# One row of the modulation gate made by a single product of a ones matrix with the summed rows

## What was changed

The bias of the gate is now laid into partition 0 of the cleared gate part of `acc_ada` by GpSimd (`gate_start`), and VectorE adds every row to it. TensorE then multiplies a ones matrix with `acc_ada` itself, which sums over the partitions and spreads the result in one step. `g_post` is loaded as a row that all partitions hold (512 KB written for each layer) into `xn[:, 0]`, and VectorE multiplies the evicted gate row by it (`scale_gate`). The column sums of the gate, their bias and product on VectorE and the diagonal on ScalarE go.

```diff
+G_ROWS = [18, 31]
...
-        diag = xn[:, 0, :]
+        g_row = xn[:, 0, :]
...
@@ the queue of loads (SyncE)
+                    if r in G_ROWS:
+                        l = G_ROWS.index(r)
+                        sp.wait_ge(turned, 4 + 2 * l)
+                        sp.dma_start(g_row, a["g_post"][l].partition_broadcast(P)).then_inc(g_landed, 16)
...
@@ GpSimd
+            def gate_start(l):
+
+                if l:
+                    pool.wait_ge(gate_ps, l)
+                step(nc.gpsimd.memset(acc_ada[:, 2 * D:3 * D], 0.0))
+                pool.dma_start(acc_ada[0:1, 2 * D:3 * D], a["b_ada"][l:l + 1, 2 * D:3 * D]).then_inc(gate_base, 16)
+
+            gate_start(0)
...
             count_windows()
+            gate_start(1)
...
@@ ScalarE
-            def gate_diag(l):
-
-                act.wait_ge(gate_col_ready, l + 1)
-                for kt in range(KD):
-                    ins = nc.scalar.activation(diag[:, kt * P:(kt + 1) * P], ident[:, :], ACT.Copy,
-                                               scale=gate_col[:, kt:kt + 1])
-                ins.then_inc(gdiag_ready, 1)
...
             evict_cols(2, 0)
-            gate_diag(0)
             split_to(b0 + 5)
...
-                    act.wait_ge(diag_ready, 3)
+                    act.wait_ge(diag_ready, 1)
...
-                    if n == 7:
-                        gate_diag(l)
...
@@ VectorE
-            def add_row(dst, v, kt):
-
-                if kt == 0:
+            def add_row(dst, v, kt, fresh=True):
+
+                if kt == 0 and fresh:
                     return nc.vector.tensor_scalar(dst, v, cact[:, 0:1], None, ALU.mult)
...
-                    if l == 1 and c == 0:
-                        dve.wait_ge(mod_ps, 1)
+                    dve.wait_ge(gate_base, 16 * (l + 1))
                     dst = acc_ada[:, 2 * D:3 * D]
-                    step(add_row(dst, raw[:, r % RAW, 0:D], 2 * c))
+                    step(add_row(dst, raw[:, r % RAW, 0:D], 2 * c, False))
...
-                    step(nc.vector.tensor_tensor(mod[:, 16:24], acc[:, 4, 16:24],
-                                                 colB[:, 24 * l + 16:24 * l + 24], ALU.add))
-                    nc.vector.tensor_tensor(gate_col[:, :], mod[:, 16:24],
-                                            colA[:, A_GPOST + 8 * l:A_GPOST + 8 * l + 8], ALU.mult)\
-                      .then_inc(gate_col_ready, 1)
...
+            def scale_gate(l):
+
+                dve.wait_ge(gate_sb, l + 1)
+                dve.wait_ge(g_landed, 16 * (l + 1))
+                step(nc.vector.tensor_tensor(gate_row, gate_row, g_row, ALU.mult))
...
                 for c in OUT1_ORDER[:3 if l else 2]:
                     stream_to(w_at[("out1", l, c)] + LEAD)
+                scale_gate(l)
...
-                dve.wait_ge(gate_sb, l + 1)
...
@@ TensorE
-                pe.wait_ge(gdiag_ready, l + 1)
+                pe.wait_ge(ada_ready, 2 * l + 1)
                 for nh in range(2):
-                    ins = nc.tensor.matmul(acc[:, 4 + nh, :], ones[:, :], diag[:, nh * 512:(nh + 1) * 512],
-                                           start=True, stop=True)
+                    ins = nc.tensor.matmul(acc[:, 4 + nh, :], ones[:, :],
+                                           acc_ada[:, 2 * D + nh * 512:2 * D + (nh + 1) * 512], start=True, stop=True)
...
             pe.wait_ge(u_ready, TT)
-            sum_modulation(0, 1)
...
-                    if n == 6:
-                        sum_modulation(l, 1)
```

More of the change, by code:

```diff
@@ L174, in two_blocks_kernel @@
         shift1 = sb("shift1", [P, 2, KD])
-        gate_col = sb("gate_col", [P, KD])
         gq = sb("gq", [P, 2])
@@ L265, in two_blocks_kernel @@
         gate_ps = sem("gate_ps")
+        gate_base = sem("gate_base")
+        g_landed = sem("g_landed")
         gate_sb = sem("gate_sb")
@@ L301, in two_blocks_kernel @@
         y_high = sem("y_high")
-        gate_col_ready = sem("gate_col_ready")
-        gdiag_ready = sem("gdiag_ready")
         tap_ready = sem("tap_ready")
@@ L1523, in side @@
                         dst = acc_ada[:, 2 * D:3 * D]
-                        step(add_row(dst, side_raw[i % 2][:, 0:D], 2 * c))
+                        dve.wait_ge(gate_base, 16 * (l + 1))
+                        step(add_row(dst, side_raw[i % 2][:, 0:D], 2 * c, False))
                         add_row(dst, side_raw[i % 2][:, D:2 * D], 2 * c + 1).then_inc(side_done, 1)
@@ L1755, in _, with modulation @@
             dve.sem_inc(colsd_ready, 1)
[L1757 to L1767, removed]
-                    step(nc.vector.tensor_tensor(mod[:, 16:24], acc[:, 4, 16:24],
-                                                 colB[:, 24 * l + 16:24 * l + 24], ALU.add))
-                    nc.vector.tensor_tensor(gate_col[:, :], mod[:, 16:24],
-                                            colA[:, A_GPOST + 8 * l:A_GPOST + 8 * l + 8], ALU.mult)\
-                      .then_inc(gate_col_ready, 1)
-                    dve.sem_inc(diag_ready, 2)
+            def modulation(l):
+                dve.wait_ge(mod_ps, 1)
+                step(nc.vector.tensor_tensor(mod[:, 0:16], acc[:, 3, 0:16], colB[:, 24 * l:24 * l + 16], ALU.add))
+                step(nc.vector.tensor_copy(shift1[:, l, :], mod[:, 0:8]))
+                step(nc.vector.scalar_tensor_tensor(out=gain1[:, l, :], in0=mod[:, 8:16], scalar=1.0,
+                                                    in1=colA[:, A_GPRE + 8 * l:A_GPRE + 8 * l + 8], op0=ALU.add,
+                                                    op1=ALU.mult))
+                dve.sem_inc(diag_ready, 1)
+            def scale_gate(l):
+                dve.wait_ge(gate_sb, l + 1)
+                dve.wait_ge(g_landed, 16 * (l + 1))
+                step(nc.vector.tensor_tensor(gate_row, gate_row, g_row, ALU.mult))
             def y_low(l, k):
@@ L1823, in _ @@
                     stream_to(b0 + 4)
-                    modulation(0, 1)
                     lambda_parts()
@@ L1858, in _ @@
                     if n == 7:
-                        modulation(l, 1)
                         convolve(l)
@@ L1888, in _ @@
                         normalise(0, 4)
-                        modulation(1, 0)
+                        modulation(1)
                     dve.wait_ge(rs_ready, n_rs)
@@ L2599, in spread_gate, with sum_modulation @@
             def spread_gate(l):
-                pe.wait_ge(gdiag_ready, l + 1)
+                pe.wait_ge(ada_ready, 2 * l + 1)
                 for nh in range(2):
-                    ins = nc.tensor.matmul(acc[:, 4 + nh, :], ones[:, :], diag[:, nh * 512:(nh + 1) * 512],
-                                           start=True, stop=True)
+                    ins = nc.tensor.matmul(acc[:, 4 + nh, :], ones[:, :],
+                                           acc_ada[:, 2 * D + nh * 512:2 * D + (nh + 1) * 512], start=True, stop=True)
                 ins.then_inc(gate_ps, 1)
[L2607 to L2612, removed]
+            def sum_modulation():
+                pe.wait_ge(ada_ready, 2)
+                for j in range(16):
+                    ins = nc.tensor.matmul(acc[:, 3, j:j + 1], acc_ada[:, j * P:(j + 1) * P], ones[:, 0:1],
                                            start=True, stop=True)
@@ L2714, in _ @@
                 if l == 0:
-                    sum_modulation(1, 0)
+                    sum_modulation()
             def ffn(q, n_s):
```

## What the kernel has to compute

```python
c_act = jax.nn.silu(c)                                   # (1, 1024)
for l in range(2):
    mod = c_act @ w_ada[l] + b_ada[l]                    # (1, 3072)
    shift, scale, gate = jnp.split(mod, 3, axis=-1)
    h = rms_norm(x, g_pre[l]) * (1.0 + scale[:, None, :]) + shift[:, None, :]
    proj = h @ w_in[l]
...
    y = jnp.concatenate([y_a, y_p], axis=-1) @ w_out[l]
    x = x + gate[:, None, :] * rms_norm(y, g_post[l])
```

## The kernel as it stood

| what | value |
|---|---|
| time, median of three runs | 1283.18 us (1282.92 to 1283.85) |
| span of the profiled execution | 1278.9 us |
| TensorE busy | 1245.7 us, 97% |
| VectorE busy | 892.5 us, 70% |
| ScalarE busy | 646.7 us, 51% |
| share of the chain that ended last | TensorE 86%, VectorE 6%, DMA 4%, ScalarE 2% |
| DMA in the first three of 40 slices | 340, 340, 347 GB/s |

### Profiler output for the unedited kernel

The page is one execution under the profiler, slowest core; times in us unless marked ns, Lnnn a source line. Parts: engine busy times, 40 slices in busy tenths (PEclk is TensorE's granted clock), DMA queues, the critical chain, the costliest instruction groups (busy, mean ns, idle before and its releaser), DMA issues.

```text
span 1278.9 us, 19534 instructions
## 1 busy us (share of the span) xinstructions
PE 1245.7 (97%) x7706; PEld 1107.8 (87%) x7706; DVE 892.5 (70%) x967; ACT 646.7 (51%) x838; POOL 164.7 (13%) x216
## 2 busy tenths in 40 slices
PE   6988999999999999989999999999999999999998
PEld 5886899888888899978988888888889998988887
DVE  6879666676666767987766667666667787766665
ACT  5535545554444456864544444444446675644442
POOL 6210100088200120000100002000001221200000
PEclk8999899999999999999999999999999999999999
DMA  9996495455555362324555554655554444456551
GB/s 340 340 347 233 130 323 182 141 199 184 184 189 197 120 216 67 127 72 132 197 184 182 193 195 141 223 198 197 180 185 163 148 148 155 152 188 197 197 197 66
DMA packets 169345, 236.89 MB, mean 185 GB/s; under 512 B 5332, under 2 KB 148864, under 8 KB 168256
## 3 DMA queue, kind: packets, MB, share of 16 engines
q1 hardware_dynamic: 168128, 234.57, 54.5%
q0 software_dynamic: 752, 0.86, 0.3%
q10 hardware_dynamic: 400, 0.56, 0.1%
HBM read 234.92 MB, written 1.05 MB: 185 GB/s over the span
## 4 chain that ended last, share of the span: by engine, by line
PE 86%; DVE 6%; DMA 4%; ACT 2%; POOL 1%; issue 1%; SPq 0%; ACTq 0%; DVEq 0%; POOLq 0%
PE acc L2425 23%; PE acc L2427 12%; PE acc L2461 5%; PE acc L2462 5%; PE acc L2463 5%; PE acc L2443 4%; PE acc L2444 3%; PE acc L2445 3%; DMA region<-in_w_ada_dram 2%; DVE region L1494 2%; DMA raw<-in_w_in_dram 2%; PE acc L2479 2%; PE acc L2962 2%; PE acc L2481 2%; PE acc L2480 2%; PE acc L2375 2%
## 5 line engine op out<-in xcount | busy, mean ns | idle before, releaser
L1487 DVE TENSOR_TENSOR wlo<-raw,whi 128x2048 fp32r<-128x2048 f32 (+1 forms) x201 | 454.1, 2261 | 186.1 <-ACT whi L798 184.6
L798 ACT ACTIVATE whi<-raw 128x2048 fp32r<-128x2048 f32 (+1 forms) x201 | 378.5, 1886 | 179.9 <-PE acc L2463 113.2
L2425 PE MATMUL acc<-hT,whi 128*128 128x512 f32 x1280 | 320.2, 392 | 0.5 <-ACTq L879 0.5
L2425 PEld LDWEIGHTS acc<-hT,whi 128*128 128x128 f32 x1280 | 232.4, 189 | 43.9 <-issue 0.7
L2427 PEld LDWEIGHTS acc<-hT,wlo 128*128 128x128 f32 x1280 | 174.7, 190 | 12.5
L2427 PE MATMUL acc<-hT,wlo 128*128 128x256 f32 x1280 | 178.5, 282 | 0.0
L2461 PE MATMUL acc<-whi,sT_hi 128*128 128x512 f32 x320 | 126.0, 394 | 3.9 <-DVE wlo L1487 2.0
L2462 PE MATMUL acc<-wlo,sT_hi 128*128 128x512 f32 x320 | 125.7, 393 | 0.0
L2463 PE MATMUL acc<-whi,sT_lo 128*128 128x512 f32 x320 | 125.1, 391 | 0.0
L2443 PE MATMUL acc<-whi,hT 128*128 128x256 f32 x416 | 120.2, 289 | 1.1 <-DVE hT L1577 1.1
L2444 PE MATMUL acc<-wlo,hT 128*128 128x256 f32 x416 | 117.6, 283 | 0.0
(11 more groups left out here) (366 smaller groups left out, 1952.7 us busy)
## 6 DMA issues: line engine op xcount, KB each, us to landing
raw<-in_ffn_w_in_dram SPq DMA_DIRECT2D x88, 1024.0 KB, 5.1
raw<-in_ffn_w_out_dram SPq DMA_DIRECT2D x44, 1024.0 KB, 4.9
raw<-in_w_in_dram SPq DMA_DIRECT2D x18, 1024.0 KB, 6.4
raw<-in_diff_w_in_dram SPq DMA_DIRECT2D x12, 1024.0 KB, 5.3
raw<-in_nsa_w_in_dram SPq DMA_DIRECT2D x10, 1024.0 KB, 5.1
proj<-in_w_ada_dram SPq DMA_DIRECT2D x16, 512.0 KB, 8.7
raw<-in_w_out_dram SPq DMA_DIRECT2D x8, 1024.0 KB, 5.1
raw<-in_w_in_dram SPq DMA_DIRECT2D x8, 768.0 KB, 9.8
```

Source lines behind the costliest of these rows:

```text
L798: nc.scalar.activation(whi[:, w % SPL, 0:n], raw[:, r % RAW, 0:n], ACT.Copy).then_inc(hi_ready, 1)
L1487: nc.vector.tensor_tensor(wlo[:, w % SPL, 0:n], raw[:, r % RAW, 0:n], whi_f[:, w % SPL, 0:n], ALU.subtract).then_inc(raw_done, 1)
L2425: nc.tensor.matmul(o, hi[:, kt, cs], hT[:, :, kt, :], start=kt == 0, stop=False)
```

## Timing with the edit

The edit hardly moved the run time (-0.28%).

The changed kernel takes 1280.02 us, the median of 18 runs (1278.81 to 1283.9); the kernel before took 1283.71 us in the 18 runs measured beside it (1281.19 to 1291.68). The ratio is 0.9972 with a 95% interval from 0.9959 to 0.9986, so the change makes the kernel 0.28% faster, 3.7 us by the medians. Five of the 18 runs of the kernel before lie between 1289 and 1292 us and none of the changed kernel's above 1284 us; the lowest times are only 2.4 us apart.

A forecast was written before the change was run, and what follows sets the result against it. VectorE, waiting once for ScalarE's weight copy, was taken to bound the first layer, and TensorE the second. 1283.18 - 1.35 - 1.68 = 1280.15 us; predicted 1280.2 us, from 1278.6 to 1282.3.

The forecast's parts named there:

- The second layer's column sums: Second layer, 150 to 240 us, where TensorE is the chain: taking the gate's sums off TensorE saves 1.68 us.
- The diagonal on ScalarE: First layer: eight ScalarE products (2.14 us on the chain) go, the weight copy starts at landing, VectorE's idle 1.35 us is won.
- The first layer's column sums: First layer on TensorE: removing them is worth nothing, since TensorE waits 1.87 us for a weight chunk soon after.
- The added work: Row multiplies of about 1.22 us mostly fall into idle time, 512 KB row loads into queues with room; nothing charged.
- The way to a slower kernel: Both row multiplies (2.5 us) and loads (about 1.5 us each) join the chain, only 1.68 us won: 1287.0 us; slower 0.05.

## Review

### Why the prediction was right in its total and wrong in one term

The forecast was 1280.2 us, and 1280.02 us was measured, against 1283.71 us before. That the two agree to 0.2 us is partly luck: 3.03 us were to be saved, from 1283.18 us, and the medians differ by 3.69 us. The main cause is that the gate's work between its row sums and its spreading product has left the two engines that were waited for. With the column sums of both layers on TensorE, the first layer's diagonal on ScalarE and two small products on VectorE put back, unused, the changed kernel took 1283.58 us, 3.56 us more, and no less than the kernel before (1283.71 us beside the changed kernel, 1282.76 us beside this one). Four of its eleven executions took over 1290 us; without them its median is 1282.63 us, 2.6 us more, and 2.6 us is also what the traces give for the two layers.

**The second layer's column sums, forecast at 1.68 us: right.** TensorE works there without a pause, so sixteen one-column products cost their own length. The stretch from the first layer's end to the second's is 1.76 us shorter (112.05 to 110.29 us). Over ten traces it is 111.9 us on average with the sums and 110.0 us without. In timed runs they cost 1.36 us when put back alone, which lies within the intervals, and 2.49 us in a pair of kernels timed side by side.

**The diagonal on ScalarE, forecast at VectorE's idle 1.35 us: the place was right, the size of the term was not.** The forecast took one execution's idle time for what every execution would win. In the two profiled executions the weight copy now starts when its chunk has landed (95.52 us instead of 96.69), VectorE no longer waits, and it passes the place in 5.23 instead of 6.88 us, 1.65 us less. Of these, 0.3 us belong to a term that the forecast left out: the bias and the product with `g_post` have gone from VectorE as well. Two things take from that. First, the landing moves: in six traces in which no diagonal stood before the copy, the copy started anywhere from 95.20 to 97.50 us, and VectorE then waited 0.00, 0.00, 0.31, 0.68, 1.35 and 1.77 us, 0.7 us on average, where the diagonal at its old place always made it wait 1.35 to 1.43 us. So about half of the 1.35 us is to be had, and with the two small products 1.0 us on average.

Second, in the two executions with the earliest copy, 0.95 us went back to TensorE's clock: it waited 3.61 us for a weight chunk, was granted 0.50 of its clock from 120 to 125 us, its products came every 0.43 instead of 0.23 us, and the first layer ended 39.00 us after the copy instead of 38.05 us. The changed kernel's profiled execution had also come to the place 0.51 us late, behind a load, so that VectorE was 1.14 us ahead of the kernel before and the end of the layer only 0.21 us. Over the six traces the first layer is 0.7 us shorter on average from that place on. That the clock took the win back is read from these traces. Four unused products in that wait did keep the clock at 1.00 and TensorE waited for VectorE again (1.53 us), but the kernel was not faster (1280.81 us), as its chunk landed later and time was lost elsewhere. Put back at its old place alone, the diagonal made the kernel 1.76 us slower (1281.78 us), more than the traces explain, in a measurement whose interval is about 1.6 us to either side.

The Trainium skill, in "TensorE: Matmul & The Clock Gate", Part 1, says that the gate knows only a half and a full rate, and that how many products run at the lower one differs from run to run. The traces agree: spacings of 0.43 and 0.23 us, and behind two waits of nearly the same length (3.61 and 3.60 us) a granted clock of 0.50 in one kernel and 0.66 in another over the same five microseconds.

**The first layer's column sums, forecast at nothing because TensorE waits behind them: right in the trace, not settled by the timed runs.** With them gone, TensorE's wait near 94 us grew from 1.87 to 3.27 us. With them put back alone the wait was 1.83 us and nothing behind it came later than in the changed kernel, in a quick execution. The median was 1280.86 us, 0.84 us more; by the ratios to the kernel before beside each (0.9991 and 0.9972) it was 2.4 us, with intervals that just overlap. A cost of these sums that the trace does not show is therefore not ruled out.

**The added work, forecast as free: right.** The row multiplies last 1.22 us each, as long as the product of the same size in the kernel before. The first fills idle time (6.05 us remain); the second stands ahead of the last gated halves, which close up behind it, and the transposes after them keep their whole 1.97 us. The way to a slower kernel that was named, both multiplies and both loads on the chain, did not happen: the 512 KB rows landed 5.9 and 8.0 us after they were issued, at 109.5 and 176.4 us, and VectorE used them at 128.5 and 240.9 us.

**What stays open.** The two first profiles differ by 1.3 us and the medians by 3.7 us. The profiled executions of the kernel before (spans 1278.9 and 1279.8 us) are among its quickest, while the changed kernel's is a typical one. Also, the changed kernel's profiled execution lost 0.76 us of its lead between 245 and 600 us, with granted clocks of 0.87 and 0.79 from 555 to 565 us, where the kernel before had 1.00. Part of the difference of the medians lies in executions of 1289 us and more: 21 of 108 with all the old work in place, 1 of 88 with some or all of it gone. Where the clock is on record for them, it averaged 0.984 to 0.987 over the span. Why they come with the old work, and where they lose their time, no trace shows, nor what an ordinary execution of the kernel before does in its other two microseconds. How the win divides between the layers is known from traces: 1.9 us for the second on average, and about 0.7 us for the first.

### What to carry to other kernels

Where one engine has no idle time over a whole stage, even products one column wide cost their length; count them there at full price. Where the same engine waits soon after, the trace here shows them hidden. An idle time that ends with a copy is worth only what lies between the end of the removed work and the landing of the copy's data, and one trace shows that landing once: give such a term a range. An engine that comes earlier to a wait can wait longer in one piece; if its clock is lower behind that wait, the loss has to be taken off the win. A median moves with its rare long executions, so their number should be read beside it.

### What the runs showed of the hardware

- The start of the same weight copy, released by the landing of a 1 MB load in a stretch where the queues moved 333 to 388 GB/s (90 to 95 us), varied from 95.20 to 97.50 us among six kernels that load the same up to there.
- A semaphore increment without an instruction behind a 2.29 us subtraction on VectorE released ScalarE at 89.44 us, while the subtraction started only at 91.65 us; the same increment tied to a small product behind it came after its end. The Trainium skill, in "Perfetto Trace Analysis", section "DVE / Act Engine Instruction (TENSOR_ADD, Activation, etc)", describes for VectorE and ScalarE that the sequencer pushes an instruction into a wait queue and is then ready for the next; the trace agrees.
- The length of TensorE's last wait does not tell the clock behind it. Four traces have a wait of 3.60 to 3.62 us near 120 us. Behind it the granted clock over 120 to 125 us was 0.50, 0.52 and 0.66 in three of them; in the fourth the wait ended at 122.83 us and the products behind it came every 0.23 us at once, with a clock of 1.00. Behind waits of 2.00, 2.02 and 2.18 us it was 1.00, 0.68 and 0.66 over the same five microseconds.
